# Three shared phases for large and little experts, and output slabs of 512 columns

**Trace summary.** How to read it: one execution, slowest core, us unless ns; L and a number is a source line. 1 busy time by engine, 2 the same in 40 slices (tenths; PEclk the granted TensorE clock), 3 DMA queues, 4 the chain that set the end, 5 groups by cost and what they waited for, 6 DMA issues and landing times. The chain is left out here.

```text
span 2454.4 us, 33887 instructions
## 1 busy us (share of the span) xinstructions
PE 2223.6 (91%) x12605; PEld 1797.3 (73%) x12605; DVE 1508.3 (61%) x2010; ACT 1026.9 (42%) x1306; POOL 106.7 (4%) x119
## 2 busy tenths in 40 slices
PE   5789998987999999999999999875998989999995
PEld 0278886544899988788888999764777777778783
DVE  1355555565564566767765444446576666899896
ACT  2333332212554433333332443322455554677773
POOL 1000000000000012121110000000000000000000
PEclk9889999999999999999999999995999999999997
DMA  9833334998667644343443666612487777899992
GB/s 363 334 87 88 94 89 163 336 345 317 186 191 223 185 130 141 113 125 108 128 130 112 180 180 184 252 61 89 147 263 243 257 257 234 298 359 389 350 369 108
DMA packets 285407, 503.57 MB, mean 205 GB/s; under 512 B 18758, under 2 KB 158577, under 8 KB 283495
## 3 DMA queue, kind: packets, MB, share of 16 engines
q1 hardware_dynamic: 280310, 481.54, 58.8%
q0 software_dynamic: 4976, 20.43, 2.4%
HBM read 499.78 MB, written 2.13 MB: 204 GB/s over the span
## 5 line engine op out<-in xcount | busy, mean ns | idle before, releaser
L189 DVE TENSOR_TENSOR w_lo<-raw,w_hi 128x1024 fp32r<-128x1024 f32 x720 | 875.8, 1236 | 564.3 <-ACT w_hi L185 541.1
L185 ACT ACTIVATE w_hi<-raw 128x1024 fp32r<-128x1024 f32 x720 | 752.3, 1058 | 766.4 <-PE bank L197 737.6
L195 PE MATMUL bank<-h_hi,w_hi 128*128 128x256 f32 (+1 forms) x1664 | 513.5, 309 | 29.1 <-DVE w_lo L189 29.1
L197 PE MATMUL bank<-h_hi,w_lo 128*128 128x256 f32 (+1 forms) x1664 | 507.3, 305 | 0.0
L196 PE MATMUL bank<-h_lo,w_hi 128*128 128x256 f32 (+1 forms) x1664 | 507.1, 305 | 0.0
L195 PEld LDWEIGHTS bank<-h_hi,w_hi 128*128 128x128 f32 x1664 | 319.9, 192 | 46.8 <-issue 29.5
L196 PEld LDWEIGHTS bank<-h_lo,w_hi 128*128 128x128 f32 x1664 | 319.8, 192 | 14.5 <-issue 1.9
L197 PEld LDWEIGHTS bank<-h_hi,w_lo 128*128 128x128 f32 x1664 | 319.6, 192 | 13.0
L195 PE MATMUL bank<-w_hi,ys_hi 128*128 128x512 f32 x384 | 154.5, 402 | 20.2 <-DVE p_tmp L1880 11.4
L263 PE MATMUL bank<-raw,cpad 128*32 128x512 f32 x768 | 147.7, 657 | 23.4 <-DMA raw<-in_ada_w 23.4
L196 PE MATMUL bank<-w_lo,ys_hi 128*128 128x512 f32 x384 | 153.4, 399 | 0.0
(11 more groups left out here) (403 smaller groups left out, 3083.5 us busy)
## 6 DMA issues: line engine op xcount, KB each, us to landing
raw<-in_w_in SPq DMA_DIRECT2D x240, 512.0 KB, 3.9
raw<-in_ada_w SPq DMA_DIRECT2D x192, 512.0 KB, 7.9
raw<-in_moe_w_gate SPq DMA_DIRECT2D x128, 512.0 KB, 5.2
raw<-in_moe_w_up SPq DMA_DIRECT2D x128, 512.0 KB, 5.4
raw<-in_moe_w_down SPq DMA_DIRECT2D x128, 512.0 KB, 5.7
raw<-in_w_ssd_out SPq DMA_DIRECT2D x32, 512.0 KB, 4.6
raw<-in_w_hy_out SPq DMA_DIRECT2D x32, 512.0 KB, 3.5
raw<-in_w_o SPq DMA_DIRECT2D x32, 512.0 KB, 3.7
```

Source lines behind the costliest of these rows:

```text
L185: act.activation(self.k.w_hi[:, j % HL, :], self.k.raw[:, j % RAW, :], ACT.Copy).then_inc(self.hi_ready, 1)
L189: dve.tensor_tensor(self.k.w_lo[:, j % HL, :], self.k.raw[:, j % RAW, :], self.k.w_hi[:, j % HL, :].bitcast(F32), ALU.subtract).then_inc(s ...
L195: pe.matmul(out, lhs[0], rhs[0], start=start, stop=False)
L197: return pe.matmul(out, lhs[1], rhs[0], start=False, stop=stop)
```

**Starting point.**

- time, median of 3 runs: 2464.54 us (2463.76 to 2468.31)
- profiled execution, its own time: 2456.0 us
- its span in the profile: 2454.4 us
- TensorE busy: 2223.6 us, 91%
- VectorE busy: 1508.3 us, 61%
- ScalarE busy: 1026.9 us, 42%
- moved by DMA: 503.57 MB, mean 205 GB/s
- large and little experts, about: 1745 to 2150 us of the span
- experts of one tile, about: 2140 to 2425 us of the span

**Task.**

```python
def hier_moe(h, w_rg, b_rg, w_re, b_re, w_gate, w_up, w_down):
    g_logits = (h @ w_rg).astype(F32) + b_rg.astype(F32)
    g_prob = jax.nn.softmax(g_logits, axis=-1)
    _, g_idx = lax.top_k(g_logits, 1)
...
    hid = jax.nn.silu(jnp.einsum('bld,edf->blef', h, w_gate)) * jnp.einsum('bld,edf->blef', h, w_up)
    hid = hid * combine.astype(h.dtype)[..., None]
    return jnp.einsum('blef,efd->bld', hid, w_down)
```

**Modification.** The order of the slabs becomes a list that all engines follow. A pair (large h, little h+1) has three phases of 16 slabs: gate of the large expert with output of the little one before; up of the large with gate of the little; up of the little with output of the large. An output slab holds two row tiles of the hidden width and 512 columns, so that one block of 512 columns is complete after two slabs, and is added up while later blocks run. The last output of each light group is split and spread in four pieces instead of one.

```diff
+        order = phase("g" * 8, g=(GATE, 0))
+        for h in range(0, BOTH, 2):
+            if h:
+                order += phase("gggddgdgddgdgdgd", g=(GATE, h), d=(DOWN, h - 1))
+            order += phase("uuluuluuluulllll", u=(UP, h), l=(GATE, h + 1))
+            order += phase("vdvdvdvdvdvdvdvd", v=(UP, h + 1), d=(DOWN, h))
+        for e in range(BOTH, EXPERTS):
+            order += phase("ggggggggdddduuuuuuuudddd", g=(GATE, e), u=(UP, e), d=(DOWN, e - 1))
+        order += phase("dddddddd", d=(DOWN, EXPERTS - 1))
+        place_of = {slab: n for n, slab in enumerate(order)}
...
+            kind, e, q = order[n]
+            g, m = who(e)
+            if kind == DOWN:
+                a = w_down[:, ds(base[g] + m, 1)][:, :, 2 * (q % 2):2 * (q % 2) + 2, (q // 2) * 512:(q // 2 + 1) * 512]
...
@@ tensor @@
-                def down(e, half, fts):
+                def down(e, j):
+                    n, slab = j // 2, down_slab(e, j)
+                    if j == 0:
+                        pe.wait_ge(s.hidt_lo, e + 1)
...
+                for kind, e, q in order:
+                    if kind == GATE:
...
+                        project(e, gate_slab, q, 0)
+                        if large(e) and e and q == 0:
+                            turn_hidden(e - 1)
+                        if little(e) and q == 4:
+                            turn_hidden(e - 1)
...
+                    elif kind == UP:
+                        if q == 0 and large(e) and e:
+                            pe.wait_ge(s.hsm, e // 2)
+                            pe.wait_ge(s.hid, e)
+                        if q == 0 and not large(e):
+                            pe.wait_ge(s.hidt_lo, e)
                         project(e, up_slab, q, 2)
...
@@ scalar: light_highs @@
+                    for n in range(4):
+                        cols = slice(n * 512, (n + 1) * 512)
+                        if q:
+                            act.wait_ge(st.w_used, down_slab(PER * (q + 2) - 1, 2 * n + 1) + 1 + HL + st.base)
+                            act.activation(lout_hi[:, cols], k.psum[4 + n][:], ACT.Copy).then_inc(s.lhi, 1)
...
@@ vector @@
-                def add_up(e, half):
+                def add_up(e, n):
...
+                for n, (kind, e, q) in enumerate(order):
+                    st.split_lo(dve, 0, 0, n)
+                    if kind == GATE:
...
+                        if little(e) and q == 5:
+                            hidden(e - 1)
...
+                    elif kind == UP:
...
+                        if little(e) and q == 0:
+                            hidden_lo(e - 1)
+                        if little(e) and q in (4, 6):
+                            add_up(e - 1, q // 2 - 2)
```

More of the change, by code:

```diff
@@ L1976, in tiles_of, with phase @@
             return TT if large(e) else 1
-        def mixed(e, q):
-            return 2 * q - 4 if little(e) and q > 4 else q
+        GATE, UP, DOWN = "gate", "up", "down"
+        def phase(pattern, **of):
+            seen = dict.fromkeys(of, 0)
+            out = []
+            for a in pattern:
+                out.append((*of[a], seen[a]))
+                seen[a] += 1
+            return out
+        order = phase("g" * 8, g=(GATE, 0))
[4 more added lines that the diff above has]
+            order += phase("vdvdvdvdvdvdvdvd", v=(UP, h + 1), d=(DOWN, h))
@@ L1982, in gate_slab @@
+        for e in range(BOTH, EXPERTS):
+            order += phase("ggggggggdddduuuuuuuudddd", g=(GATE, e), u=(UP, e), d=(DOWN, e - 1))
+        order += phase("dddddddd", d=(DOWN, EXPERTS - 1))
+        place_of = {slab: n for n, slab in enumerate(order)}
         def gate_slab(e, q):
-            return q if e == 0 else 24 * e - 8 + mixed(e, q)
+            return place_of[GATE, e, q]
         def up_slab(e, q):
[L1986 to L1991, removed]
@@ L1993, in expert_src @@
-        def expert_src(n, base):
[L1995 to L2006, removed]
-            else:
[L2008 to L2012, removed]
+            return place_of[UP, e, q]
@@ L2013, in expert_src, with down_slab @@
+        def down_slab(e, j):
+            return place_of[DOWN, e, j]
+        def expert_src(n, base):
+            kind, e, q = order[n]
+            g, m = who(e)
+            if kind == DOWN:
+                a = w_down[:, ds(base[g] + m, 1)][:, :, 2 * (q % 2):2 * (q % 2) + 2, (q // 2) * 512:(q // 2 + 1) * 512]
+            else:
+                a = (w_up if kind == UP else w_gate)[:, ds(base[g] + m, 1)][:, :, 2 * q:2 * q + 2, :]
             return a.rearrange("p e k f -> p (e k) f")
@@ L2021, in _ @@
                 for n in range(24 * EXPERTS):
-                    if n == 16:
+                    if n == gate_slab(1, 0):
                         sp.wait_ge(s.first, 2)
@@ L2047, in _ @@
                 pool.tensor_tensor(halves8[:], k.ident[:, 0:SM], k.ident[:, SM:P], ALU.add).then_inc(s.halves, 1)
-                pool.wait_ge(s.summed, 2 * BOTH)
+                pool.wait_ge(s.summed, 4 * BOTH)
                 pool.dma_start(fin[:], io["final_g"][0].partition_broadcast(P)).then_inc(s.in_r, 16)
@@ new lines, in down @@
+                def down(e, j):
+                    n, slab = j // 2, down_slab(e, j)
+                    if j == 0:
+                        pe.wait_ge(s.hidt_lo, e + 1)
+                    if e < BOTH and j % 2 == 0:
+                        if large(e) and e + max(n - 1, 0) > 0:
+                            pe.wait_ge(s.summed, 4 * e + max(n - 1, 0))
+                        if little(e):
+                            pe.wait_ge(s.summed, 4 * e - (1 if n < 2 else 0))
+                    if e == BOTH and j == 0:
+                        pe.wait_ge(s.summed, 4 * BOTH)
+                    if e == BOTH + PER and j == 0:
+                        pe.wait_ge(s.lread, 8)
+                    pe.wait_ge(st.lo_ready, slab + 1 + st.base)
+                    for kk in range(2):
+                        ft = 2 * (j % 2) + kk
+                        w = (st.hi(slab, 2)[:, kk, :], st.lo(slab, 2)[:, kk, :])
+                        if little(e):
+                            mm = mm2(k.psum[4 + n][:], hidt_hi[:, ft, 0:P], w, ft == 0, ft == 3)
+                        elif large(e):
+                            for t in range(TT):
+                                tok = slice(t * P, (t + 1) * P)
+                                mm = mm3(pe, k.psum[4 + 2 * (n % 2) + t][:], (hidt_hi[:, ft, tok], hidt_lo[:, ft, tok]), w,
+                                         ft == 0, ft == 3)
+                        else:
+                            mm = mm3(pe, k.psum[4 + n][:], (hidt_hi[:, ft, 0:P], hidt_lo[:, ft, 0:P]), w,
+                                     e % PER == 0 and ft == 0, e % PER == PER - 1 and ft == 3)
+                    mm.then_inc(st.w_used, 1)
@@ L2177, in spread @@
                 def spread(q, n):
-                    if n == 0:
-                        pe.wait_ge(s.lread, q + 1)
+                    pe.wait_ge(s.lread, 4 * q + n + 1)
                     for t in range(TT):
@@ L2191, in _ @@
                 pe.wait_ge(s.halves, 1)
[L2192 to L2195, removed]
+                pe.wait_ge(s.back, 1)
+                for kind, e, q in order:
+                    if kind == GATE:
+                        if q == 0 and e:
+                            pe.wait_ge(s.silud, e)
+                        if q == 0 and large(e) and e:
                             pe.wait_ge(s.gs, e // 2)
-                    for q in range(8):
                         project(e, gate_slab, q, 0)
-                        if e and q == (3 if little(e) else 4):
+                        if large(e) and e and q == 0:
                             turn_hidden(e - 1)
[L2201 to L2209, removed]
+                        if little(e) and q == 4:
+                            turn_hidden(e - 1)
+                        if e >= BOTH and q == 4:
+                            turn_hidden(e - 1)
+                    elif kind == UP:
+                        if q == 0 and large(e) and e:
+                            pe.wait_ge(s.hsm, e // 2)
+                            pe.wait_ge(s.hid, e)
+                        if q == 0 and not large(e):
+                            pe.wait_ge(s.hidt_lo, e)
                         project(e, up_slab, q, 2)
@@ L2212, in _ @@
                             fold_gate(e)
-                        if little(e) and q >= 4:
-                            down(e - 1, 1, (q - 4,))
                         if e >= 9 and e % PER == 1 and q % 2 == 1:
                             spread(e // PER - 2, q // 2)
[L2217 to L2221, removed]
+                    else:
+                        if e == EXPERTS - 1 and q == 0:
+                            turn_hidden(e)
+                        down(e, q)
                 for n in range(4):
@@ L2260, in hidden_hi @@
                     if e:
-                        act.wait_ge(st.w_used, down_slab(e - 1, 1, 3) + 1 + HL + st.base)
```

(179 more changed lines are left out.)

**Outcome.** Change in run time: -1.7%.

The kernel after takes 2423.97 us (median, 2420.85 to 2425.57), the kernel before, run beside it, 2466.23 us: 42 us less, a ratio of 0.9828 with a 95% interval of 0.981 to 0.9845. The forecast was 2443 us, with 2430 as its lower bound.

What follows compares the result with a forecast made beforehand. TensorE was taken to set the pace in the stage of large and little experts. From 2464.5 us, 17 us for the pairs (20 less 3 at the handover) and 4 us at the end gave 2443 us, range 2430 to 2457.

Steps and rivals of the forecast that it cites:

- only idle time could be won: Stage of large and little experts: matmul count stays, so only TensorE's 7.7 us idle per pair can be saved.
- VectorE's chain at the first little up slab: Start of output/up: `hidt_lo` comes after `hidden`, three splits and a subtraction, some 6.7 us, about 5.6 covered; 1.2 us wait left.
- 5 us for each pair: Stage of large and little experts: 7.7 us idle less 2 to 3 us left; four pairs give back 20 us.
- the small wait expected behind it: After the 1.2 us wait at the first little up slab: a small wait, together 2 to 3 us per pair.
- a step to be 0.235 us: Pairs: a matmul advances every 0.235 us, so a large slab takes 2.8 us and a little one 0.94 us.
- The 3 us deducted for the handover to the experts of one tile: Passage from the pairs to the experts of one tile: some 3 us lost, turning 20 us into 17 us.
- The end: 4 us forecast: Last light output read in four pieces, three under matmuls, where TensorE waited 5.1 us: 4 us gained.
- The rival, loads slowed by output slabs of 512 columns: Where DMA is full, 64 slabs at 0.3 us more cost 19 us; with new waits about 2475 us; slower 0.06.
- A new wait in each phase: Part of the rival: 12 waits of 1 us, one per phase, added to slower loads for about 2475 us.
- a mean that is comfortable: Pairs: mean slab time of 1.9 us on TensorE against 1.14 us for a split on VectorE.

**Why the prediction was right in kind and too small.**

**The main cause.** The alternating order took the waits out of the stage of large and little experts. With the new order and the output slabs and additions again in halves of 1024 columns, the expert part took 669.8 us instead of 696.7 from the first expert matmul to the last spread (whole time 2436.26 us): 22.6 us less in the stage of large and little experts, and 5.2 less at the end, where the last light output was still read in four pieces. With everything but the order it was 10.6 us shorter, 4.4 of that in the stage of large and little experts and 5.8 at the end (whole time 2450.81 us). Both together gave 37.1 us (659.6 us), 32.7 in that stage. There the small output blocks are worth 10.1 us on top of the new order (367.6 to 357.5 us): they take away a wait of 1.7 us in each pair for banks that are not yet added up, and one behind it.

**What the order cured** were two things. Before, nine little slabs stood in a row in each pair and four to five in other places; TensorE uses one in 0.91 us, VectorE splits one in 1.13 us and had 1.2 to 2.5 us of adds and products in between. With half of VectorE's split left out for little slabs, 10 of the 13.5 us of such waits in the old order went, and a pair took 96.1 us instead of 99.6. The other thing was a chain: transposes, ScalarE, VectorE and one more split had to be done before a large expert's first output slab, with a single little slab to cover them. It cost 2.85 us of idle time in each pair, and neither half splits nor finer adds changed that. The new order puts three little slabs there and leaves 0.66 us. A third wait, 0.82 us in each pair before a large expert's first up slab, behind ScalarE's gate activations and rounding, went too; no run separates its cause.

**The forecast that only idle time could be won, and that VectorE's chain at the first little up slab would remain,** was right in the main: TensorE's busy time moved by 3.8 us in the whole kernel, and that chain is the only wait that the profile shows in a pair. Of 8.5 us saved in a pair, 7.0 are idle time of the profile.

**The step that failed: 5 us for each pair.** It took 7.7 us of idle time and left 2 to 3 of it, so that four pairs gave 20 us; they gave 32.7. A pair took 91.1 us instead of 99.6, which is 8.5 us saved and not 5. First, what was left was set too large: 0.68 us of idle time, not 2 to 3. The chain from `hidden` (the product of gate and up) to the first little up slab took 6.1 us, where some 6.7 had been reckoned, so that it left 0.66 us and not 1.2, and the small wait expected behind it did not come. Secondly, idle time is less than what a stop costs. After 1.35 us of idle time the next matmul started 1.52 us later than it would have, for a matmul is recorded as 0.39 us but the next one starts 0.227 us after it, so that the record covers part of each gap. Some matmuls right behind a stop also follow each other more slowly (0.28 to 0.34 us in that place). The forecast took a step to be 0.235 us instead of 0.227, which changes nothing in its sum. The Trainium skill says under "Perfetto Trace Analysis", Identifying the Most-Contended Engine, that matmul busy time measures poorly how far TensorE is from its best, as matmuls are pipelined, and that the share of peak arithmetic and the busy share of weight loads are to be used instead. This trace agrees on the weight loads: TensorE was 92% busy over a pair before, which left 7.7 us, and the weight loads 74% (74.4 of 100 us); after, TensorE is 99% busy, and the loads are at 82% (74.6 of 91.1 us).

**The 3 us deducted for the handover to the experts of one tile** were too much: the stage behind it took 1.4 us more.

**The end: 4 us forecast, 5.8 measured.** The read-out of the last light output did move under the matmuls, and the wait of the weight loads for it fell from 5.1 to 1.6 us. TensorE's matmuls, which had waited 4.7 us for it, now wait 1.9 us in three places for additions to the output (`macc`). The other part is the clock: before, after 4.6 us in which TensorE stood, the spread (the matmuls that put the light output back to its tokens) ran at a granted clock of 0.57; after, it ran at 1.00.

**Left out of the sum: the granted clock in the pairs.** Matmuls that followed each other in 0.427 us instead of 0.227 cost 4.5 us in the pairs before (2.9 of it in the first matmuls of the stage, 1.6 in one pair) and 1.3 us after, all of it in the first matmuls. In another execution of the kernel before the first matmuls cost 1.3 us as well, and two pairs 3.0, so what the change won in the first matmuls is not shown to be its own. Without these costs the stage is 29.5 us shorter with the whole change, 19.4 with the order and output halves, 7.0 with everything but the order (differences of the stage's lengths less the steps at half clock): the order stays the main cause.

**The rival, loads slowed by output slabs of 512 columns, did not come.** They add packets (285,407 to 301,790), but in the stage where the DMA is nearly full the time changed by 1.4 us in 295. A new wait in each phase did not arise either; the one wait that is left stands in one phase of three.

The Trainium skill, "Perfetto Trace Analysis", Optimization Strategy, says that interleaving stages in which a different engine is the most contended may help. The traces agree and show that the grain matters here: the same three phases with eight large and then eight little slabs made a pair 97.3 us, alternating slabs 91.1; of that run's 15.0 us of waits in the stage 5.0 came from the product of gate and up being made later, and not from the splits.

**What stays open.** The traces give 37 us to the experts, the medians 42 us. The stage ahead of the experts, which the change does not touch, reached the first expert matmul between 1734.5 and 1746.8 us in seven traces. In the trace of the kernel after it did so 5.0 us later than in both traces of the kernel before, and the granted clock accounts for that: it was 0.50 from 871.9 to 878.7 us and from 991.4 to 994.8 us, 10.2 us in all at half speed, which costs 5.1 us; both traces of the kernel before had 1.00 there at the same work. A later set of eleven executions of the kernel before had a median of 2462.97 us (2455.82 to 2469.50), 39 us above the kernel after. The rest of some 2 to 5 us is put down to that stage by this spread alone, which is not shown: the timed executions of the kernel before were not traced.

**What to carry to other kernels.**

Where slabs of two lengths feed one engine, compare the short one with the time of the engine that prepares it, and count that engine's other work that stands in the same queue: a mean that is comfortable says nothing about a run of short slabs. Alternate the two slab by slab, and put long slabs or enough short ones between a chain's start and its reader. Price a stop of TensorE by the start-to-start time of matmuls around it, not by the idle time of the page.

**What the runs showed that was not expected.**

The granted clock of TensorE fell in one of three pairs that were otherwise alike. In the kernel before, a wait of 2.85 us (only 0.44 us busy in the 3.3 us shown) was followed by a stretch at a mean of 0.60; the same wait in the pair ahead of it and in the last one was not. The four traces of kernels with the old order have 16 waits of 2.5 to 2.9 us in this place; at 10 of them the clock fell, from one to four times in a trace. In the three with the new phases, whose longest stop in the pairs is 0.66, 1.26 and 1.67 us, it did not fall behind any of them. At the end a stop of 4.6 us was followed by 0.57. Busy time and granted clock (the third figure from the right in a row is the clock, in shares of full speed), kernel before:

```profile
1985.60:1988.90 3.30, 0.44 (x3) 0.13 (x2) 2.66 (x4) 3.30 (x5) 0.00 (x0) 1.00 0.61 240
1989.00:1993.00 4.00, 4.00 (x12) 3.17 (x12) 3.06 (x3) 0.98 (x2) 0.00 (x0) 0.60 0.58 161
...
2418.90:2423.50 4.60, 0.38 (x2) 0.00 (x0) 2.09 (x4) 2.06 (x4) 0.00 (x0) 0.98 0.00 0
2423.90:2431.20 7.30, 7.19 (x16) 3.82 (x16) 4.56 (x7) 0.00 (x0) 0.00 (x0) 0.57 0.00 0
```

The same stretch at the end of the kernel after, with no long stop ahead of it:

```profile
2392.50:2399.10 6.60, 4.72 (x19) 2.60 (x17) 4.57 (x8) 0.60 (x1) 0.00 (x0) 1.00 0.00 0
```

The two levels are seen in the steps from matmul to matmul, 0.227 us and 0.427 us for 512 columns, the levels of 2.4 and 1.2 GHz. So a shorter stop gave back more than its own length here.
